# A seven-deep ring of weight pieces in the front of a streaming encoder layer, each piece made three steps ahead

## The chip, the core and the metric

The kernel runs on one core of a Trainium2 chip. The core's engines run side by side and meet at semaphores: TensorE (matmuls), VectorE, ScalarE, GpSimd (elementwise work and some transfers), and SyncE, whose queue issues most of the transfers between HBM and the core's memory (SBUF). The metric is the device time of one execution in microseconds (us). Several executions are timed, and one more fact comes from the profile: one execution recorded instruction by instruction.

## The reference

One layer of a hybrid encoder for 256 prompt tokens and 64 sample tokens, width 2048:

```
proj = rms_norm(x) @ w_in                 # columns: q | k | v | u, 1024 each
o    = differential attention of q, k, v  # 8 heads, block-causal, own and cached keys
s    = ssm(u)                             # 64 groups, 64 complex states each, a scan over time
s    = s * sigmoid(s @ w_glu + b_glu)
x    = x + concat(o, s) @ w_out
q2   = rms_norm(x) @ w_peer_q             # product keys, top 16 of 128*128 experts a head
x    = x + sum over the picked experts of gate * gelu(x . u_e) * v_e
```

Outputs are x for both token groups, the new keys and values, and the last states.

## The kernel before

All weights are float32 and are streamed from HBM in blocks of 128 x 2048 words into `ring`, which has four slots. TensorE multiplies in two parts: a quarter of a block (128 x 512, a *piece*) is split into a high half, rounded by ScalarE (`high_piece`, the copy of ring into `w_parts[:, q, 0, :]`), and a low half, the remainder, by VectorE (`front_low`, into `w_parts[:, q, 1, :]`; behind the front by GpSimd in `low_parts` or by VectorE in `low`). TensorE then takes three products for each output: high by high, high by low, low by high.

The *front* is the stretch up to the second norm: pieces p = 0 to 207, that is blocks 0 to 31 of w_in, 4 of w_glu and 16 of w_out (`B_PQ` = 52 blocks). Behind it come w_peer_q and the experts' two tables, about three quarters of the time.

Order is written out by hand. Each engine runs its own loop over p; in step p it takes its part of piece p and then the other work that is put at that p, such as normalisation, the state scan, or attention. For TensorE, pieces 0 to 31 are products that give u by channels (`input_columns`); pieces 32 to 127 give q, k, v by tokens (`token_rows`, three token tiles a piece, sixteen pieces for one group of 512 columns); pieces from 128 on are w_glu and w_out. Four semaphores tie the pieces together: `w_hi` counts high halves, `f_lo` low halves of the front, `w_used` pieces that TensorE is done with, and `slot0` to `slot3` blocks that have landed. SyncE loads block b once all low halves of block b - 4 are made. `w_parts` has four places, so before a high half is written, TensorE must have used the piece that was there:

```
if b:
    act.wait_ge(S["w_used"], 4 * b + q - 3)
```

Other work that matters here, by the step in which it stands:

- VectorE, step 17, `norm_columns`: a column of norm factors from PSUM (`rst`), which TensorE wants behind the first product of piece 16.
- VectorE, steps 16 to 37: powers of the state matrix, `weighted_inputs`, `inputs_out` (u out of PSUM; steps 20 to 23 and 34, 35). The count `u_out` reaches 8 at the end of step 35. TensorE's `own_kernels` (pairs 0 and 1 behind piece 36, two pairs a step after that) and SyncE's store of u to HBM wait for it; the store and the eight loads that bring u back stand in SyncE's queue ahead of the loads of blocks 13 and on.
- VectorE, steps 62 to 77: the scan over the states. Step 76 sets `hin`; ScalarE's step 78 then copies the states (`states_of`, two copies, `hci`), and VectorE's step 77 copies the other part (`hc`).
- ScalarE, steps 51, 67, 83, 99, 115, 131, `project_out(c, n)`: empties the PSUM banks of one group of sixteen pieces, tile by tile (`in_out`), ahead of that step's piece. The first piece of the next group but one, in `token_rows`, waits for it: piece 80 (c = 3) wants `in_out` 6, 7 and 8 for its three token tiles, and 7 comes from `project_out(2, 0)` in step 83.
- TensorE, pieces 80 to 111, `pair_outputs`: the outputs of the state part, which also wait for `hc` and `hci`.

Of the kernel before, what the change touches and what calls it, by code (L numbers as in the profile page):

```python
# [7 lines left out]
F32 = mybir.dt.float32  # L8
F32R = mybir.dt.float32r
# [4 lines left out]
ACT = mybir.ActivationFunctionType  # L14
AX = mybir.AxisListType

P = 128
# [5 lines left out]
DC = D // P  # L23
# [13 lines left out]
EPS = 1e-6  # L37
LAM_INIT = 0.8 - 0.6 * math.exp(-0.3 * 0)
SLOTS = 4
SECS = [48, 48, 32]  # L40
SECTIONS = len(SECS)
SEC_AT = [sum(SECS[:s]) for s in range(SECTIONS)]
# [15 lines left out]
B_PQ = B_OO + N_OUT // 2  # L58
# [28 lines left out]
def build(nc, io):  # L87
    ctx = ExitStack()

    def sb(name, shape, dt=F32):  # L90
        return ctx.enter_context(nc.sbuf_tensor(name, shape, dt))
# [4 lines left out]
    with ctx:  # L96

        ring = sb("ring", [P, SLOTS, BLOCK])
# [1 line left out]
        iota = sb("iota", [P, PK])[:, :]  # L100
        experts = sb("experts", [P, 29392])
        x_parts = sb("x_parts", [P, 2, DC, T], F32R)
        w_parts = sb("w_parts", [P, 4, 2, 512], F32R)
        with ExitStack() as front:
            small = front.enter_context(nc.sbuf_tensor("small", [P, 1024], F32))
        h_parts = sb("h_parts", [P, 2, 2, TP], F32R)
# [157 lines left out]
        S = {n: sem(n) for n in names}  # L264

        class Chain:
# [24 lines left out]
        S5IN = [(prm[:, 2, :], io["log_dt"]), (prm[:, 0, :], io["a_re"]), (prm[:, 1, :], io["a_im"])] + [  # L291
            (bcin[:, i, :], io[n]) for i, n in enumerate(("b_re", "b_im", "c_re", "c_im"))]
        ALL_CONSTS = 16 * len(CONSTS)

        def low_of(block):

# [234 lines left out]
        def _(act):  # L531
            act.dma_start(g1, io["norm1_g"]).then_inc(S["g1"], 16)
            def high_piece(b, q):

                if q == 0:
                    act.wait_ge(S[f"slot{b % SLOTS}"], 16 * (b // SLOTS + 1))
                if b:
                    act.wait_ge(S["w_used"], 4 * b + q - 3)
                act.activation(w_parts[:, q, 0, :], ring[:, b % SLOTS, 512 * q:512 * (q + 1)], ACT.Copy).then_inc(S["w_hi"], 1)  # L539

            def high(b):
                for q in range(4):
# [10 lines left out]
            def project_out(c, n):  # L553

                (t0, r), m = TILES[n], NT * c + n
                if c < 4:
                    dst = (q_tok, k_tok)[c // 2][0:r, n, 512 * (c % 2):512 * (c % 2) + 512]
                else:
                    dst = v_tok[c - 4][0:r, n, :]
                act.wait_ge(S["w_used"], 4 * (8 + 4 * c + 4))  # L560
                if c == 2 and n == 0:
                    act.wait_ge(S["hc"], 2)
                    act.wait_ge(S["h_out"], 32)
                if n < 2:
                    act.activation(dst, bank(m % 4), ACT.Copy, scale=rstd[:, n:n + 1]).then_inc(S["in_out"], 1)
                else:
                    act.activation(dst, psum[64:128, m % 4, :], ACT.Copy, scale=rstd[64:128, 2:3]).then_inc(S["in_out"], 1)
# [143 lines left out]
            for p in range(16, 4 * B_PQ + 1):  # L711
                b, q = divmod(p, 4)
                if p >= 51 and (p - 51) % 16 == 0 and p <= 131:
                    for n in range(NT):
                        project_out((p - 51) // 16, n)
                if p in (139, 147):
                    k0 = 4 * (p == 147)
                    for k in range(4):
                        gate_of_y(k0 + k)
                        if k:  # L720
                            s_high(k0 + k - 1)
                    s_high(k0 + 3)
                high_piece(b, q)
                if p == 28:
                    act.wait_ge(S["lam_e"], 1)
                    act.activation(lam2, lam2, ACT.Exp).then_inc(S["lam"], 1)
                if 0 <= p - F_AT - 3 < 16:
                    state_weights_out(p - F_AT - 3)
                if p == F_AT + 30:
                    for par in range(2):  # L730
                        act.wait_ge(S["hin"], 1)
                        act.activation(*states_of(1, par), ACT.Copy).then_inc(S["hci"], 1)
                for kind in range(2):
                    n, late = divmod(p - Q_NORM[kind], 3)
                    if 0 <= n < NT and late == 0:
                        squares(kind, n)
                    if 0 <= n < NT and late == 2:
                        head_std(NT * kind + n)
                for f in range(6):
                    if p == Y_FILLS[f]:  # L740
                        y_out(f)
                if p in (109, 116):
                    y_save(int(p == 116))
                if 0 <= p - QKT_AT - 4 < 6:
                    heads_T_out(2 * (p - QKT_AT - 4))
                    heads_T_out(2 * (p - QKT_AT - 4) + 1)
                if 120 <= p < 128:
                    y_high(p - 120)
                for u in range(NT * HEADS):
                    if p == unit_at(u) + 10:  # L750
                        values_out(u)
                    if p == unit_at(u) + 8:
                        weights_T_out(u)
                    if p == unit_at(u) + 4:
                        exponentials(u)
                for n in range(NT):
                    if p == O_NORM[n] + 2 - (n == 2):
                        output_std(n)
                for m in range(2 * NT):
                    if p == O_TURN[m] + 4 - (m >= 4):  # L760
                        o_high(m)
                if p >= 187 and (p - 187) % 8 < 4 and p < 187 + 24:
                    x2_square(4 * ((p - 187) // 8) + (p - 187) % 8)
                if p >= 192 and (p - 192) % 8 == 0:
                    x2_rows_out((p - 192) // 8)
                if 204 <= p < 208:
                    parts_high(p - 196)


            for p in range(4 * B_PQ + 1, 4 * B_PQ + 4):  # L770
                high_piece(*divmod(p, 4))
            for dc in range(8):
                parts_high(dc)
                if dc % 2:
# [87 lines left out]
            for s in range(SECTIONS):  # L862
# [47 lines left out]
                for k in range(n):  # L910
                    if k + 1 < n:
                        hidden_high(s, k + 1)
                    c = (SEC_AT[s] + k) // GI
# [18 lines left out]
        def _(dve):  # L932
            chain = Chain(dve, "dve")

            def tt(out, a, b, op):
                return dve.tensor_tensor(out, a, b, op)  # L936
# [5 lines left out]
            def front_low(p):  # L942
                b, q = divmod(p, 4)
                dve.wait_ge(S["w_hi"], p + 1)
                tt(w_parts[:, q, 1, :], ring[:, b % SLOTS, 512 * q:512 * (q + 1)], w_parts[:, q, 0, :].bitcast(F32),
                   ALU.subtract).then_inc(S["f_lo"], 1)

            def x_low(dc):
# [337 lines left out]
            for p in range(4 * B_PQ):  # L1286
# [4 lines left out]
                if p in (139, 147):  # L1291
# [3 lines left out]
                        gated(k0 + k)  # L1295
                        s_low(k0 + k - 1)
                    s_low(k0 + 3)
                front_low(p)
                if p == 4:
                    dve.wait_ge(S["s5exp"], 1)  # L1300
                    tt(mag, dt, are, ALU.mult).then_inc(S["s5dt"], 1)
# [314 lines left out]
        def _(pe):  # L1616
# [7 lines left out]
            def input_columns(b, dc, q, column):  # L1624

                c = slice(column, column + 128)
                pe.matmul(psum[:, b, 0:384], w_parts[:, q, 0, c], xd[:, dc, 0:384], start=dc == 0, stop=False)
                pe.matmul(psum[:, b, 0:TP], w_parts[:, q, 0, c], xd[:, dc, 384:640], start=False, stop=False)
                return pe.matmul(psum[:, b, 0:T], w_parts[:, q, 1, c], xd[:, dc, 0:T], start=False, stop=dc == DC - 1)
# [214 lines left out]
                ins.then_inc(S["x2_tr"], 1)  # L1844

            for p in range(4 * B_PQ):
                b, q = divmod(p, 4)
                pe.wait_ge(S["f_lo"], p + 1)
                if p < 32:
                    c, dc = divmod(p, DC)  # L1850
                    if c == 0:
                        pe.wait_ge(S["x_lo1"], 2 * dc + 2)
                    for k in range(4):
                        if p == DC and k == 0:
                            pe.wait_ge(S["rb"], 1)
                        if p == DC and k == 1:
                            pe.wait_ge(S["rst"], 1)
                        ins = input_columns(4 * c + k, dc, q, 128 * k)
                    ins.then_inc(S["w_used"], 1)
                elif b < N_IN:  # L1860
                    token_rows((p - 32) // DC, p % DC, q)
                elif b < B_OS:
                    c, dc = divmod(p - 4 * B_GLU, 8)
                    if c == 0:
                        pe.wait_ge(S["y_lo"], dc + 1)
                    gated_columns(c, dc, q)
                elif b < B_OO:
                    t, dc = divmod(p - 4 * B_OS, 8)
                    if t == 0:
                        pe.wait_ge(S["s_lo"], dc + 1)  # L1870
                    mixed_columns(t, 8 + dc, q)
                else:
                    t, dc = divmod(p - 4 * B_OO, 8)
                    if t == 0:
                        pe.wait_ge(S["o_lo"], 5 + dc // 4)
                    mixed_columns(4 + t, dc, q)

                if p in (4, 7, 10, 13):
                    norm_sums(p // 3 - 1, p // 3)
# [142 lines left out]
            for s in range(SECTIONS):  # L2022
                n = SECS[s]
                if s == 0:
                    for b in range(n):
# [3 lines left out]
                        if 1 <= b <= 4:  # L2029
                            if b >= 3:  # L2030
                                pe.wait_ge(S["xs_rows"], b - 2)
                            for k in range(4):
                                ins = pe.transpose(psum[0:T_SAMPLE, 2 + b % 2, 128 * k:128 * k + 128], xn2T[:, 4 * (b - 1) + k, T_PROMPT:T], ident[:, :])
# [99 lines left out]
```

## Time and profile before

| what | us |
|---|---|
| median of 3 runs | 2244.74 |
| the runs | 2241.02, 2245.45, 2244.74 |
| the profiled execution's own time | 2241.02 |
| its span, first to last instruction | 2239.2 |
| TensorE busy in the span | 2175.7 |
| VectorE busy in the span | 1693.8 |
| ScalarE busy in the span | 1115.6 |

The profile is of one execution. In its rows PE is TensorE, PEld its weight loads, DVE VectorE, ACT ScalarE, POOL GpSimd, SP SyncE. L936 is line 936 of the kernel; where a helper records every operation (L936 is `tt`), the names of the tiles tell them apart. A busy time says when an engine had an instruction in work; the idle time before an instruction is put down to the event that came last. Matmuls are pipelined: the span of one reaches into the next, so the pace of TensorE is read from the distance between two starts. PEclk is the clock that was granted to TensorE, 1.00 for 2.4 GHz; it has two levels, and a mean between 0.5 and 1 tells how long it was at the lower one.

### The profile page before, as it was taken

How to read it: one execution, taken by the hardware profiler on the slowest of the kernel's cores; microseconds unless marked ns; L12 is line 12 of the kernel's file. 1: busy time of each engine (PE TensorE's matmuls, PEld its weight loads, DVE VectorE, ACT ScalarE, POOL GpSimd, SP SyncE). 2: the span in 40 equal slices, each digit the busy share in tenths (PEclk: the TensorE clock that was granted, in tenths of full speed). 3: DMA queues.
4: the chain of work that ended last, by engine and by line, in shares of the span. 5: the costliest groups of instructions: out<-in, count | busy, mean ns of one | idle time of the engine just before them, and what ended most of it. 6: DMA issues, size and time to landing. Idle time of an engine off the chain costs nothing.

```text
span 2239.2 us, 34779 instructions
## 1 busy us (share of the span) xinstructions
PE 2175.7 (97%) x12708; PEld 1913.9 (85%) x12708; DVE 1693.8 (76%) x3039; ACT 1115.6 (50%) x2089; POOL 555.3 (25%) x451
## 2 busy tenths in 40 slices
PE   8898999899999999999999999999999999999998
PEld 7786887779899999999888888888888888888887
DVE  6968874665566884876688888787688888878966
ACT  5232445654544545555455544555555554555554
POOL 1013220000276897558111111111011111111100
PEclk9899999899999999999999999999999999999999
DMA  6543237223443555776899997888788898888864
GB/s 231 127 116 117 94 102 247 76 76 132 170 152 134 179 187 176 223 240 229 306 349 365 363 349 297 332 317 318 273 311 347 349 372 318 310 317 326 329 229 152
DMA packets 127302, 539.38 MB, mean 241 GB/s; under 512 B 27872, under 2 KB 62160, under 8 KB 66448
## 3 DMA queue, kind: packets, MB, share of 16 engines
q1 hardware_dynamic: 61888, 358.62, 45.0%
q0 software_dynamic: 20656, 141.68, 15.4%
q10 hardware_dynamic: 44640, 37.56, 5.4%
q8 instruction: 67, 1.10, 0.2%
q14 instruction: 51, 0.42, 0.1%
HBM read 507.02 MB, written 28.38 MB: 239 GB/s over the span
## 4 chain that ended last, share of the span: by engine, by line
PE 82%; DVE 12%; ACT 3%; issue 2%; DMA 0%; ACTq 0%; DVEq 0%; SPq 0%
PE psum L1985 10%; PE psum L2006 10%; PE psum L2008 10%; PE psum L2007 10%; PE psum L1620 8%; PE psum L1621 7%; PE psum L1622 7%; DVE experts L936 5%; PE psum L1986 5%; DVE w_parts L936 4%; PE psum L1960 3%; PE psum L1644 1%; PE psum L1646 1%; PE psum L1645 1%; ACT w_parts L539 1%
## 5 line engine op out<-in xcount | busy, mean ns | idle before, releaser
L539 ACT ACTIVATE w_parts<-ring 128x512 fp32r<-128x512 f32 x1296 | 806.7, 630 | 813.5 <-PE psum L2008 340.3
L936 DVE TENSOR_TENSOR w_parts<-ring,w_parts 128x512 fp32r<-128x512 f32 x1040 | 701.4, 692 | 373.8 <-ACT w_parts L539 367.9
L1985 PE MATMUL psum<-x_parts,w_parts 128*128 128x512 f32 x1280 | 453.6, 399 | 3.5 <-DVE w_parts L936 1.7
L1620 PE MATMUL psum<-x_parts,w_parts 128*128 128x256 f32 (+1 forms) x1344 | 410.5, 305 | 10.5 <-DVE experts L936 5.8
L2006 PE MATMUL psum<-w_parts,h_parts 128*128 128x512 f32 x1024 | 399.8, 390 | 3.7 <-DVE h_parts L936 2.7
L2007 PE MATMUL psum<-w_parts,h_parts 128*128 128x512 f32 x1024 | 398.9, 390 | 0.0
L2008 PE MATMUL psum<-w_parts,h_parts 128*128 128x512 f32 x1024 | 398.9, 390 | 0.0
L1621 PE MATMUL psum<-x_parts,w_parts 128*128 128x256 f32 (+1 forms) x1344 | 397.2, 296 | 0.0
L1622 PE MATMUL psum<-x_parts,w_parts 128*128 128x256 f32 (+1 forms) x1344 | 397.1, 295 | 0.0
L510 POOL TENSOR_TENSOR w_parts<-ring,w_parts 128x512 fp32r<-128x512 f32 x256 | 337.3, 1325 | 203.1 <-ACT w_parts L539 194.6
L1986 PE MATMUL psum<-x_parts,w_parts 128*128 128x256 f32 x1280 | 359.2, 281 | 0.0
L1985 PEld LDWEIGHTS psum<-x_parts,w_parts 128*128 128x128 f32 x1280 | 240.4, 188 | 67.0 <-DVE w_parts L936 7.7
L1620 PEld LDWEIGHTS psum<-x_parts,w_parts 128*128 128x128 f32 x1344 | 257.1, 191 | 17.5 <-issue 11.9
L1621 PEld LDWEIGHTS psum<-x_parts,w_parts 128*128 128x128 f32 x1344 | 257.7, 192 | 0.7
L1622 PEld LDWEIGHTS psum<-x_parts,w_parts 128*128 128x128 f32 x1344 | 257.3, 191 | 0.0
L1986 PEld LDWEIGHTS psum<-x_parts,w_parts 128*128 128x128 f32 x1280 | 241.8, 189 | 0.0
L2006 PEld LDWEIGHTS psum<-w_parts,h_parts 128*128 128x128 f32 x1024 | 192.6, 188 | 45.1 <-DVE w_parts L936 3.1
L2008 PEld LDWEIGHTS psum<-w_parts,h_parts 128*128 128x128 f32 x1024 | 192.6, 188 | 40.3
L2007 PEld LDWEIGHTS psum<-w_parts,h_parts 128*128 128x128 f32 x1024 | 192.7, 188 | 39.7
L527 POOL DMA_INDIRECT experts<-in_peer_v,experts x64 | 76.0, 1187 | 459.8 <-DVE experts L1553 376.9
L936 DVE TENSOR_TENSOR experts<-experts 128x256 f32<-128x256 f32 (+11 forms) x371 | 173.3, 479 | 14.6 <-ACT experts L849 6.5
L527 POOL DMA_INDIRECT experts<-in_peer_u_rows,experts x64 | 73.6, 1150 | 423.1 <-DVE experts L1548 422.2
(233 smaller groups left out, 2536.5 us busy)
## 6 DMA issues: line engine op xcount, KB each, us to landing
ring<-in_peer_u SPq DMA_DIRECT2D x128, 1024.0 KB, 4.8
ring<-in_peer_v SPq DMA_DIRECT2D x128, 1024.0 KB, 5.1
ring<-in_w_in SPq DMA_DIRECT2D x32, 1024.0 KB, 4.8
ring<-in_w_out SPq DMA_DIRECT2D x16, 1024.0 KB, 4.8
ring<-in_w_pq SPq DMA_DIRECT2D x16, 1024.0 KB, 4.8
g_tmp<-experts ACTq DMA_DIRECT2D x16, 1024.0 KB, 5.9
experts<-g_tmp ACTq DMA_DIRECT2D x16, 1024.0 KB, 8.1
experts<-in_xT SPq DMA_DIRECT2D x8, 640.0 KB, 9.3
```

The lines of the kernel that those rows point to most:

```text
L510: pool.tensor_tensor(w_parts[:, q, 1, :], ring[:, k, 512 * q:512 * (q + 1)], w_parts[:, q, 0, :].bitcast(F32), ALU.subtract).then_inc(S["w ...
L527: pool.indirect_dma_start(rows[b], None, table, bass.IndirectOffsetOnAxis(ap=ids[:, k:k + 1], axis=0)).then_inc(S[f"gr{b}"], 16)
L539: act.activation(w_parts[:, q, 0, :], ring[:, b % SLOTS, 512 * q:512 * (q + 1)], ACT.Copy).then_inc(S["w_hi"], 1)
L936: return dve.tensor_tensor(out, a, b, op)
L1620: pe.matmul(out, w_parts[:, q, 0, c], moving(0), start=start, stop=False)
L1621: pe.matmul(out, w_parts[:, q, 0, c], moving(1), start=False, stop=False)
L1622: return pe.matmul(out, w_parts[:, q, 1, c], moving(0), start=False, stop=stop)
L1985: pe.matmul(bank(b % 2), w_parts[:, q, 0, 128 * d:128 * d + 128], both_of(dc), start=dc == 0, stop=False)
L1986: ins = pe.matmul(bank(b % 2, TP), w_parts[:, q, 1, 128 * d:128 * d + 128], both_of(dc)[:, 0:TP], start=False, stop=dc == DC - 1)
L2006: pe.matmul(out, high, w_parts[:, q, 0, :], start=first, stop=False)
L2007: pe.matmul(out, high, w_parts[:, q, 1, :], start=False, stop=False)
L2008: ins = pe.matmul(out, low, w_parts[:, q, 0, :], start=False, stop=last)
```

## The change

`w_parts` gets seven places in the front instead of four. The 12 KB a partition that this takes come from the scratch in which GpSimd's transfers keep their descriptors: 4096 bytes instead of 16384. `piece_slot(p)` is the place of piece p: p modulo 7 in the front, p modulo 4 behind it. `slot_free(p)` is the count of used pieces at which that place is free. From step 16 on ScalarE and VectorE make both halves three pieces ahead of their step: step 16 makes pieces 16 to 19, step p makes piece p + 3. VectorE stops at piece 207, the last of the front; ScalarE goes on to 211, so that its separate loop for 209 to 211 falls away. `project_out(2, 0)` waits for `hci` as well.

```
-        w_parts = sb("w_parts", [P, 4, 2, 512], F32R)
+        w_parts = sb("w_parts", [P, PIECES, 2, 512], F32R)
...
+        def piece_slot(p):
+
+            return p % PIECES if p < 4 * B_PQ else p % 4
+
+        def slot_free(p):
+
+            if p < 4 * B_PQ:
+                return p - PIECES + 1
+            if p < 4 * B_PQ + 4:
+                return 1 + max(k for k in range(4 * B_PQ) if piece_slot(k) == p % 4)
+            return p - 3
...
-                if b:
-                    act.wait_ge(S["w_used"], 4 * b + q - 3)
-                act.activation(w_parts[:, q, 0, :], ring[:, b % SLOTS, 512 * q:512 * (q + 1)], ACT.Copy).then_inc(S["w_hi"], 1)
+                p = 4 * b + q
+                if slot_free(p) > 0:
+                    act.wait_ge(S["w_used"], slot_free(p))
+                act.activation(w_parts[:, piece_slot(p), 0, :], ring[:, b % SLOTS, 512 * q:512 * (q + 1)], ACT.Copy).then_inc(S["w_hi"], 1)
...
                 if c == 2 and n == 0:
                     act.wait_ge(S["hc"], 2)
+                    act.wait_ge(S["hci"], 2)
                     act.wait_ge(S["h_out"], 32)
...
-                high_piece(b, q)
+                for ahead in range(p if p == 16 else p + LEAD, min(p + LEAD, 4 * B_PQ + 3) + 1):
+                    high_piece(*divmod(ahead, 4))
...
-            for p in range(4 * B_PQ + 1, 4 * B_PQ + 4):
-                high_piece(*divmod(p, 4))
...
-                front_low(p)
+                if p < 16:
+                    front_low(p)
+                else:
+                    for ahead in range(p if p == 16 else p + LEAD, min(p + LEAD, 4 * B_PQ - 1) + 1):
+                        front_low(ahead)
...
-    nc = bacc.Bacc("TRN2", target_bir_lowering=False, num_devices=1)
+    nc = bacc.Bacc("TRN2", target_bir_lowering=False, num_devices=1, dynamic_dma_scratch_size=4096)
```

`PIECES` is 7 and `LEAD` is 3. `front_low` and TensorE's loop use `piece_slot(p)` in place of q; the rest of them is as before.

## Rows read from the trace of the kernel before

**Rows 1.** Windows: busy us (x instructions) by engine, then clock, DMA share, GB/s.
```profile
48.00:104.00 56.00, 43.99 (x246) 39.75 (x246) 53.73 (x126) 15.28 (x24) 0.00 (x0) 0.94 0.37 133
...
187.00:235.00 48.00, 38.93 (x173) 27.91 (x171) 42.58 (x128) 20.23 (x27) 22.02 (x23) 0.93 0.40 128
235.00:340.00 105.00, 104.14 (x543) 93.22 (x543) 81.14 (x119) 43.40 (x65) 29.45 (x19) 1.00 0.34 106
...
600.00:2239.00 1639.00, 1624.32 (x9405) 1436.12 (x9403) 1286.03 (x2173) 846.11 (x1557) 483.98 (x383) 1.00 0.75 282
```

**Rows 2.** TensorE's waits, 48 to 104 us: us in total, times, longest.
```profile
PE psum L1627 <- DVE w_parts L936: 6.3, 3, 4.5
PE psum L1644 <- DVE w_parts L936: 4.1, 4, 1.3
PE psum L1627 <- DVE small L1071: 1.3, 1, 1.3
```

**Rows 3.** TensorE's waits, 187 to 235 us.
```profile
PE psum L1644 <- DVE w_parts L936: 8.4, 8, 2.8
```

**Rows 4.** TensorE's waits, 235 to 600 us.
```profile
PE psum L1620 <- DVE experts L936: 5.8, 7, 1.4
...
PE psum L1644 <- DVE w_parts L936: 0.9, 1, 0.9
```

**Rows 5.** VectorE's timeline, 45 to 104 us: start, us, operation, [idle before].
```profile
50.74 0.15 DVE L1071 COPY small<-psum 128x3 f32<-128x3 f32 x1
...
73.94 1.89 DVE L936 TENSOR_TENSOR w_parts<-ring,w_parts 128x512 fp32r<-128x512 f32 x3
...
85.88 0.69 DVE L936 TENSOR_TENSOR w_parts<-ring,w_parts 128x512 fp32r<-128x512 f32 x1
...
98.39 0.28 DVE L936 TENSOR_TENSOR experts<-experts 128x64 f32<-128x64 f32 x1
```

**Rows 6.** TensorE's timeline, 68 to 116 us.
```profile
68.69 0.69 PE L1627 MATMUL psum<-x_parts,w_parts 128*128 128x384 f32 x1 [4.52 <-DVE w_parts L936]
...
101.22 0.30 PE L1676 MATMUL psum<-experts 128*128 128x32 f32 x2
...
103.52 0.50 PE L1644 MATMUL psum<-w_parts,x_parts 128*128 128x512 f32 x1 [1.33 <-DVE w_parts L936]
...
112.22 0.48 PE L1644 MATMUL psum<-w_parts,x_parts 128*128 128x512 f32 x1
...
114.94 0.48 PE L1644 MATMUL psum<-w_parts,x_parts 128*128 128x512 f32 x1
```

**Rows 7.** TensorE's timeline, 204 to 223 us.
```profile
204.50 0.79 PE L1644 MATMUL psum<-w_parts,x_parts 128*128 128x512 f32 x1 [2.77 <-DVE w_parts L936]
...
208.08 0.63 PE L1644 MATMUL psum<-w_parts,x_parts 128*128 128x512 f32 x1
...
210.22 0.55 PE L1646 MATMUL psum<-w_parts,x_parts 128*128 128x512 f32 x1
...
222.09 0.39 PE L1645 MATMUL psum<-w_parts,x_parts 128*128 128x512 f32 x1
222.32 0.39 PE L1646 MATMUL psum<-w_parts,x_parts 128*128 128x512 f32 x1
```

**Rows 8.** VectorE's timeline: the low half of step 77.
```profile
224.22 0.69 DVE L936 TENSOR_TENSOR w_parts<-ring,w_parts 128x512 fp32r<-128x512 f32 x1
```

**Rows 9.** ScalarE's timeline: the state copies, and project_out(2, 0) and (2, 1).
```profile
224.17 4.95 ACT L732 ACTIVATE experts<-experts 64x1280 f32<-64x1280 f32 x2 [3.28 <-DVEq L1361]
...
232.69 1.26 ACT L565 ACTIVATE experts<-psum,small 128x512 f32<-128x512 f32 x2 [0.41 <-PE psum L1650]
```

**Rows 10.** TensorE's timeline: the second token tile of piece 80.
```profile
233.44 0.50 PE L1644 MATMUL psum<-w_parts,x_parts 128*128 128x512 f32 x1
```

**Rows 11.** SyncE's queue behind the loads of u: start, us, what it issues.
```profile
113.89 25.87 SPq L359 DMA_DIRECT2D ring<-in_w_in  x4
```

**Rows 12.** The page's costliest groups: the gathers of GpSimd.
```profile
L527 POOL DMA_INDIRECT experts<-in_peer_v,experts x64 | 76.0, 1187 | 459.8 <-DVE experts L1553 376.9 <-DVE experts L1550 53.6 <-DVE experts L1548 19.2
```

More of the change, by code:

```diff
@@ L39 @@
 SLOTS = 4
+PIECES = 7
+LEAD = 3
 SECS = [48, 48, 32]
@@ L944, in front_low @@
                 dve.wait_ge(S["w_hi"], p + 1)
-                tt(w_parts[:, q, 1, :], ring[:, b % SLOTS, 512 * q:512 * (q + 1)], w_parts[:, q, 0, :].bitcast(F32),
+                tt(w_parts[:, piece_slot(p), 1, :], ring[:, b % SLOTS, 512 * q:512 * (q + 1)], w_parts[:, piece_slot(p), 0, :].bitcast(F32),
                    ALU.subtract).then_inc(S["f_lo"], 1)
@@ L1846, in _ @@
             for p in range(4 * B_PQ):
-                b, q = divmod(p, 4)
+                b, w = p // 4, piece_slot(p)
                 pe.wait_ge(S["f_lo"], p + 1)
@@ L1857, in _ @@
                             pe.wait_ge(S["rst"], 1)
-                        ins = input_columns(4 * c + k, dc, q, 128 * k)
+                        ins = input_columns(4 * c + k, dc, w, 128 * k)
                     ins.then_inc(S["w_used"], 1)
                 elif b < N_IN:
-                    token_rows((p - 32) // DC, p % DC, q)
+                    token_rows((p - 32) // DC, p % DC, w)
                 elif b < B_OS:
@@ L1865, in _ @@
                         pe.wait_ge(S["y_lo"], dc + 1)
-                    gated_columns(c, dc, q)
+                    gated_columns(c, dc, w)
                 elif b < B_OO:
@@ L1870, in _ @@
                         pe.wait_ge(S["s_lo"], dc + 1)
-                    mixed_columns(t, 8 + dc, q)
+                    mixed_columns(t, 8 + dc, w)
                 else:
@@ L1875, in _ @@
                         pe.wait_ge(S["o_lo"], 5 + dc // 4)
-                    mixed_columns(4 + t, dc, q)
+                    mixed_columns(4 + t, dc, w)
                 if p in (4, 7, 10, 13):
```

## The prediction

> **What bounds the kernel now.** I read the windows first. From 600 us to the end TensorE is busy 1624.32 of 1639 us at full clock, and nothing of the change runs there; so the question is the front, and there only where TensorE stands still. Two stretches stand out in [rows 1]: 48 to 104 us (TensorE 43.99 of 56, VectorE 53.73 of 56, clock 0.94) and 187 to 235 us (38.93 of 48, VectorE 42.58, clock 0.93). Between 235 and 340 us TensorE is busy 104.14 of 105.
>
> Then the waits of TensorE: in the first stretch 6.3 + 4.1 us for pieces (VectorE's low halves), in the second 8.4 us, after that 0.9 us [rows 2 to 4]. That is 19.7 us in 16 waits, the most that a deeper ring could give back directly. What else TensorE waits for in the front is not a piece.
>
> Then the timelines: what else does VectorE or ScalarE hand over in these stretches, and when? That decides what is left.
>
> **What the change moves.** No instruction is added or taken away but one wait. Before, ScalarE's step p makes piece p once TensorE has used w_used = p - 3 pieces. After, step p makes piece p + 3, whose slot was last held by piece p - 4: again w_used = p - 3. So each step of ScalarE and VectorE starts at the same place behind TensorE as before, and everything else in it (inputs_out, weighted_inputs, project_out, residual) comes no earlier. Only the pieces come three steps earlier. A wait for a piece can go; it can come back at the next thing that is not a piece. I look for that thing in both stretches.
>
> *Fill, step 16.* VectorE makes four pieces instead of one. Three in a row take 1.89 us and one 0.69 [rows 5], so 0.60 each: 1.8 us, at a time when VectorE has no idle to hide it (53.73 of 56). All else that it does up to step 35 is 1.8 us later. First the norm column (50.74), for which TensorE already waits 1.3 us [rows 2, 5]: 3.1 us after. It is paid out of later waits, as follows.
>
> *Stretch 1, pieces 16 to 38.* Piece p is now ready at the old start of step p - 3, plus 1.8, plus 0.69. The last one that holds TensorE up is 34: step 31 starts at 85.88, so 88.4 [rows 5]. Pieces 35 and 36 come at least as fast as TensorE uses them, 8 products of 0.23 us (222.09 to 222.32) or 1.84 us a piece [rows 7], so piece 36 is done at 88.4 + 3 x 1.84 = 93.9. But behind piece 36 stands own_kernels(0), which waits for u_out = 8, the last inputs_out of VectorE's step 35: 98.39 + 0.28 = 98.67 before [rows 5], 100.5 after. TensorE began own_kernels(0) at 101.22 before [rows 6]. Gain 0.7 us, and the waits have become one of 6.6 us. The wait for piece 37 (1.33) then goes, since that piece is ready.
>
> *The clock in stretch 1.* Steps 37 and 38 took 112.22 - 103.52 = 8.70 us before; a step at full clock takes 114.94 - 112.22 = 2.72 us [rows 6]. So 3.26 us were lost to the half clock (1.2 GHz instead of 2.4). After, TensorE stands still for 6.6 us. Both single idles of that kind in the trace, 4.52 us before 68.69 and 2.77 us before 204.50, left it at half clock [rows 6, 7]. From 204.50 a piece takes 208.08 - 204.50 = 3.58 us, and the pitch of 0.43 ends at 210.22, 5.7 us after TensorE resumed; 5.7 x (1 - 1.84 / 3.58) = 2.8 us lost [rows 7]. I take 2.8 for the new idle. Its bounds are 0 (clock kept) and 5.6 (twice as long). Stretch 1: 0.7 + 1.33 + 3.26 - 2.8 = 2.5 us gained. TensorE is then the bound up to piece 64, and everything behind it moves with it.
>
> *Stretch 2, pieces 64 to 80.* VectorE computes the states; the three pieces are already ahead, so it does the same work in the same time. All 8 waits of pieces 68 to 79 (8.4 us) go or shrink. But piece 80 is the first of its group of 16: its second token tile goes to a bank that project_out(2, 0) must empty first, in ScalarE's step 83. ScalarE gets there only after the state copies of step 78 (4.95 us from 224.17, when VectorE's step 76 releases them), three pieces, squares and one more piece. Before, project_out started at 232.69 after a wait of 0.41 us for TensorE [rows 9], and the tile at 233.44 [rows 10]. After, that 0.41 us is all that can be gained: ScalarE's own work ends at 232.28. TensorE has piece 80 at 224.22 + 0.69 = 224.9 [rows 8], does one tile (3 x 0.23) and stands still from 225.6 to 233.0, 7.4 us. By the same rows as in stretch 1 it resumes at half clock: 2.8 us lost, where before no product behind it was slow (clock 1.00 from 235 on [rows 1]). Stretch 2: 0.4 - 2.8 = -2.4 us. Without the clock, +0.4.
>
> *Behind it.* TensorE is the bound to 340 us [rows 1] but for one late piece, 0.9 us [rows 4]; three pieces in hand take that: +0.9.
>
> *Edits at nothing.* The new wait for hci in project_out: ScalarE's own copies, ended at 224.17 + 4.95 = 229.12 [rows 9], with 3.2 us of its own work in between; uncovered it would cost at most that queue's order, which is unchanged. From 340 to 600 us TensorE waits for no piece but scores, exponentials and residuals [rows 4], whose steps keep their place; an effect of either sign would be a change of those, and I see none. The ring's loads wait for pieces that are three earlier and are wanted three earlier. One exception: the store of u and the loads behind it on SP's queue come 1.8 us later, so the next ring load issues at 113.89 + 1.8 = 115.7 [rows 11]; ScalarE wants it at step 49, when piece 45 is used, 112.22 + 7 x 2.72 - 2.5 = 128.8 [rows 6]. Hidden by 13 us less the landing. Pieces 208 to 211 wait for one piece less than before, which no wait of TensorE shows as useful: 0, at most 0.7. Addresses move by 12 KB; no row bears on that, I take 0.
>
> *Descriptor scratch.* It shrinks from 16 to 4 KB. Only GpSimd's transfers can feel it, above all 128 gathers. A gather's instruction takes 1187 ns, and GpSimd is idle 459.8 / 64 = 7.2 us ahead of each, waiting for VectorE [rows 12]. So a lengthening under 7.2 us costs nothing.
>
> **Sum.** 2.5 - 2.4 + 0.9 = 1.0 us less. The profiled execution took 2241.02 us (span 2239.2 and 1.8 around it), so 2240.0; the median of the three runs lies 3.72 us above that execution, so 2243.7 for a median.
>
> **Rivals.**
> 1. *The clock holds.* Everything as above, but neither new idle leaves TensorE at half clock: 5.3 + 0.4 + 0.9 = 6.6 us gained, 2238.1. For it: only two idles of this kind are in these rows. Against: both, of 2.77 and 4.52 us, were followed by the low clock, and the new ones are longer. The Trainium skill ("TensorE: Matmul & The Clock Gate", Why this matters for your kernels) says that a longer idle gap between bursts of matmuls sends the clock back to half. By that rule this rival has no chance and its share goes to the forecast; the trace agrees at 68.69 and 204.50, but I leave the share as the two rows give it.
> 2. *The waits simply go.* All 16 piece waits vanish and nothing takes their place: 19.7 - 1.8 for the fill = 17.9 us, 2226.8. For it: the waits are named as piece waits. Against: u_out and in_out stand within 0.7 and 0.4 us of where TensorE is now.
> 3. *Slower: the clock stays low longer.* Place: behind own_kernels(0) and behind piece 80. If each new idle costs twice what the old one did, 5.6 us, stretch 1 gives -0.3, stretch 2 -5.2, and with +0.9 the kernel is 4.6 us slower, 2249.3. It decides from 3.3 us a site on (5.3 + 0.4 + 0.9 = 2 x 3.3); below that the kernel is faster or even. Against: the one low stretch that these rows follow to its end was over 5.7 us after TensorE resumed.
> 4. *The scratch throttles the gathers.* Above 7.2 us per gather each further us costs 128 us: 2373 for one. No row speaks for it. The Trainium skill ("Debugging Trainium Hangs", Descriptor Overflow) says that a Pool queue with more descriptors than its carve-out holds hangs. By that rule there is no slow case in between and this rival has no chance; no run here shows it.
>
> **How the numbers follow.** Runs of the kernel lie between 2241.02 and 2245.45, so 0.2% (4.5 us) is about what can be told from no change. Forecast 0.64, rival 1 0.18, rival 2 0.06, rival 3 0.09, rival 4 0.03. Faster by over 0.2%: rivals 1 and 2, 0.24. Slower: rival 4 and half of rival 3, which lies on the bound, 0.08. The rest, 0.68, is no change. The range reaches from rival 1 less 2 us of the runs' spread to rival 3: 2236 to 2249.
>
> **What would show it.** Right: waits of TensorE for w_parts in 48 to 235 us fall from 18.8 us to some 10 or less (those near pieces 28, 34 and 75 to 80 stay), and two new long ones appear: before own_kernels (about 6.6 us, released by VectorE's inputs_out) and at the second tile of piece 80 (about 7 us, released by ScalarE's project_out), each followed by products at a pitch of 0.43 us. VectorE's busy time in the front is unchanged; the norm column comes 1.8 us later. Wrong: own_kernels(0) starting well before 100 us, project_out(2, 0) well before 232 us, full pitch after the idles, or any longer stretch after 600 us.

## The result, and the profile after

The changed kernel is slower: 2250.52 us (median of 10 runs, 2249.08 to 2253.86) against 2241.31 us (10 runs of the kernel before, 2239.46 to 2247.14), a ratio of 1.0041 with a 95% interval of 1.0033 to 1.0049. The forecast was 2243.7 us and no change, its range 2236 to 2249. It stood on a median of three runs, 2244.74 us, which ten runs put at 2241.31: what has to be explained is +9.2 us where -1.0 was forecast. The profiled execution of the changed kernel has a span of 2249.0 us.

Windows of the kernel after, columns as in [rows 1]: busy us (x instructions) of PE, PEld, DVE, ACT, POOL, then clock, DMA share, GB/s.

```profile
48.00:104.00 56.00, 44.18 (x250) 40.53 (x250) 53.76 (x127) 15.95 (x26) 0.00 (x0) 0.92 0.37 134
...
100.00:110.00 10.00, 9.17 (x30) 7.92 (x31) 9.86 (x14) 0.63 (x1) 0.00 (x0) 0.50 0.67 106
110.00:120.00 10.00, 10.00 (x55) 8.70 (x54) 8.70 (x10) 1.89 (x3) 0.00 (x0) 0.91 1.60 85
...
230.00:240.00 10.00, 6.86 (x20) 5.80 (x21) 8.43 (x14) 7.92 (x12) 0.00 (x0) 0.50 0.29 106
240.00:250.00 10.00, 10.00 (x52) 8.93 (x51) 8.64 (x16) 2.95 (x5) 1.66 (x2) 0.92 0.31 105
340.00:350.00 10.00, 5.14 (x29) 4.12 (x27) 1.29 (x2) 2.15 (x5) 0.00 (x0) 0.87 1.04 277
350.00:360.00 10.00, 10.00 (x48) 8.01 (x46) 2.77 (x4) 6.81 (x15) 0.77 (x1) 0.79 0.50 173
```

In these windows TensorE is in three places at its lower level, 1.2 GHz, for some of the time or all of it: around 105, 235 and 350 us. TensorE's waits in 48 to 104, in 187 to 240 and in 340 to 360 us say what stands ahead of each (us in total, times, longest):

```profile
PE psum L1695 <- DVE experts L951: 6.3, 1, 6.3
PE psum L1646 <- DVE small L1086: 3.1, 1, 3.1
PE psum L1646 <- DVE w_parts L951: 1.3, 1, 1.3
PE psum L1663 <- DVE w_parts L951: 0.8, 1, 0.8
...
PE psum L1663 <- ACT experts L581: 7.6, 2, 7.0
PE psum L1663 <- DVE w_parts L951: 5.0, 4, 1.4
...
PE psum L1757 <- ACT experts L631: 4.9, 1, 4.9
```

L1695 is own_kernels(0), L1663 with ACT is the token tile behind project_out. These are the two new idles of the forecast (6.6 and 7.4 us there). The third, L1757, is not in the forecast. TensorE's timeline shows the pace behind each idle:

```profile
94.13 0.39 PE L1669 MATMUL psum<-w_parts,x_parts 128*128 128x512 f32 x1
100.83 0.63 PE L1695 MATMUL psum<-experts 128*128 128x32 f32 x2 [6.31 <-DVE experts L951]
...
111.52 0.57 PE L1696 MATMUL psum<-experts 128*128 128x32 f32 x2
111.92 0.39 PE L1695 MATMUL psum<-experts 128*128 128x32 f32 x2
...
233.14 0.79 PE L1663 MATMUL psum<-w_parts,x_parts 128*128 128x512 f32 x1 [7.00 <-ACT experts L581]
...
241.26 0.59 PE L1742 MATMUL psum<-experts 128*128 128x80 f32 x2
...
349.62 1.94 PE L1757 MATMUL psum<-ident,experts 128*128 128x128 f32 x8 [4.86 <-ACT experts L631]
...
353.92 0.55 PE L1668 MATMUL psum<-w_parts,x_parts 128*128 128x512 f32 x1
```

The rows with a first duration of 0.5 to 0.6 us are the last slow ones: TensorE ran at half pace for 111.9 - 100.8 = 11.1 us behind the first idle, 241.7 - 233.1 = 8.5 us behind the second, 354.3 - 349.6 = 4.7 us behind the third. The forecast had 5.7 us for each of the first two [rows 7]. Windows laid on the lower level itself (columns as above) show that the clock fell while TensorE still stood:

```profile
98.20:111.90 13.70, 11.07 (x36) 9.53 (x37) 13.46 (x20) 1.06 (x2) 0.00 (x0) 0.50 0.71 89
228.00:241.60 13.60, 8.46 (x27) 7.21 (x27) 10.25 (x20) 10.53 (x15) 0.00 (x0) 0.50 0.21 78
```

Both are almost equally long. Of the first, 2.6 us lie in the idle, of the second 5.1 us; so the longer idle has the shorter slow stretch behind it.

The whole difference lies in the front: from the start of piece 207 to the end the profiled execution takes 1642.8 us, before 1643.6. The table takes from the two timelines of TensorE when it starts pieces 16, 64, 84, 116, 120 and 207, and gives by how much each stretch between them became longer (+) or shorter (-) than before, in us. A stretch is free of what happened ahead of it. (In the runs further down, the part behind piece 207 goes from 1642.7 to 1647.1 us, and differs by 3.1 us between runs 1 and 5, whose edits are alike. So the price of an edit is read from the ratios, and the stretches tell where it arises.)

| pieces | what lies there | forecast | after |
|---|---|---|---|
| 16 to 64 | fill, own_kernels(0), first clock | -2.5 | -0.1 |
| 64 to 84 | states, piece 80, second clock | +2.4 | +2.8 |
| 84 to 116 | the late piece at 90 | -0.9 | -1.1 |
| 116 to 120 | head transposes behind y_save | 0 | +6.6 |
| 120 to 207 | w_glu, attention, w_out | 0 | +2.1 |
| sum | | -1.0 | +10.2 |

### The profile page after: what moved, and what is told of

Read it like the earlier page. It is cut to its first block, busy times and chain, and to the rows that moved or that the text cites. A ratio compares the mean times of both kernels' runs of the same rounds, so it can differ in the third digit from the quotient of the medians.

```text
span 2249.0 us, 34779 instructions
## 1 busy us (share of the span) xinstructions
PE 2177.2 (97%) x12708; PEld 1918.0 (85%) x12708; DVE 1694.4 (75%) x3039; ACT 1114.7 (50%) x2089; POOL 552.4 (25%) x451
## 4 chain that ended last, share of the span: by engine, by line
PE 84%; DVE 11%; ACT 3%; issue 1%; ACTq 0%; DMA 0%; DVEq 0%; SPq 0%
PE psum L2004 10%; PE psum L2025 10%; PE psum L2027 10%; PE psum L2026 10%; PE psum L1639 8%; PE psum L1640 8%; PE psum L1641 8%; PE psum L2005 5%; DVE experts L951 4%; DVE w_parts L951 3%; PE psum L1979 3%; PE psum L1663 2%; PE psum L1665 1%; PE psum L1664 1%; ACT w_parts L554 1%
```

## The third idle, read from the traces

Two names that the prediction did not touch. *y_save(0)* and *y_save(1)*, in ScalarE's steps 109 and 116, store the state part's output to HBM: eight transfers each, issued from ScalarE's own queue. *heads_T_out(0)* empties the first bank of transposed heads, and TensorE wants that bank again for heads_T(4), L1757 behind piece 116. ScalarE's timeline before (ACTq: its queue issues, eight in a row):

```profile
318.57 5.53 ACTq L602 DMA_DIRECT2D y_tmp<-experts  x8
...
335.60 5.88 ACTq L602 DMA_DIRECT2D y_tmp<-experts  x8
```

SyncE's timeline before:

```profile
344.92 0.33 SPq L359 DMA_DIRECT2D ring<-in_w_glu  x1
345.36 1.72 SPq L385 DMA_DIRECT2D out_k_all<-experts  x3
```

ScalarE's timeline after:

```profile
320.41 7.31 ACTq L618 DMA_DIRECT2D y_tmp<-experts  x8
...
337.44 10.30 ACTq L618 DMA_DIRECT2D y_tmp<-experts  x8
347.85 1.15 ACT L554 ACTIVATE w_parts<-ring 128x512 fp32r<-128x512 f32 x2 [9.92 <-issue]
348.90 1.06 ACT L631 ACTIVATE experts<-psum 128x512 f32<-128x512 f32 x2
```

SyncE's timeline after:

```profile
338.68 0.33 SPq L373 DMA_DIRECT2D ring<-in_w_glu  x1
339.12 2.32 SPq L399 DMA_DIRECT2D out_k_all<-experts  x3
```

The load of block 33 waits for the low half of piece 119. Before, ScalarE made that piece's high half behind y_save(1), so the load and the three k_all stores in SyncE's queue behind it came at 344.92, when y_save(1) had been issued (341.48). After, step 116 makes piece 119 first and then turns to y_save(1): the load comes at 338.68, amid the eight transfers, and the stores with it. y_save(1) holds ScalarE for 10.30 us, not 5.88; two pieces later comes heads_T_out(0), and TensorE has waited 4.86 us. So far this is a reading of two traces; the experiments test it.

## Experiments

Theory: the slowdown is two terms, the half clock behind the two idles (under-sized in the forecast) and the collision at y_save (missed). Rivals: the descriptor scratch or the moved addresses make y_save slow; the idles and late inputs themselves set the time, whatever the clock. Each ratio is against runs of the kernel before on the same chip. Where an expectation says heads_T(0), read heads_T(4), which waits for heads_T_out(0).

**1. Block 33's load and the stores behind y_save(1).**

```diff
             for b in range(N_GLU):
+                if b == 1:
+                    sp.wait_ge(S["y_sv1"], 16 * STEP)
                 load("w_glu", b, B_GLU + b)
```

> The changed kernel with one added wait: SyncE issues the load of block 33 (w_glu, b = 1) only when y_save(1) has landed, so this load and the three k_all stores queued behind it come after y_save as they did before the change. Theory (collision on the way of y_save): y_save(1) on ScalarE takes some 5.9 us again and not 10.3, TensorE's wait of 4.9 us before heads_T(0) falls below 0.5 us, the half clock behind it goes, and the kernel is some 6 us faster than the changed one: about 3.8 us (0.17%) slower than before. Rival (y_save is slow from the smaller descriptor scratch or the moved addresses): y_save(1) stays near 10 us and the time stays 9 us above before.

Measured: ratio 1.0011 (1.0001 to 1.0021). ScalarE's timeline of this run:

```profile
320.13 7.30 ACTq L620 DMA_DIRECT2D y_tmp<-experts  x8
...
337.16 5.00 ACTq L620 DMA_DIRECT2D y_tmp<-experts  x8
```

y_save(1) takes 5.00 us, TensorE's wait at the transposes is gone, and pieces 116 to 120 go from +6.6 to -0.6 us. The collision is shown, and its price: 1.0041 - 1.0011 = 0.30%, 6.7 us. y_save(0), which this edit leaves alone, stays at 7.30. No run was aimed at it. In all seven traces with the lead SyncE issues a load of the ring 0.6 us into it (at 320.99 after) and it takes 7.3 to 7.6 us; before, that load comes at 326.13, behind it. Run 2 has 6.84 us with no load amid it, so this need not be all.

**2. The small scratch alone.**

```diff
-    nc = bacc.Bacc("TRN2", target_bir_lowering=False, num_devices=1)
+    nc = bacc.Bacc("TRN2", target_bir_lowering=False, num_devices=1, dynamic_dma_scratch_size=4096)
```

> The kernel before with the smaller descriptor scratch alone (no deeper ring; the freed 12 KB stay unused). Theory: the scratch is no part of the loss, the time is that of before within 0.1%, and y_save(1) takes some 5.9 us. Rival (scratch): slower by 0.2 to 0.4%, with the gathers or y_save longer.

Measured: 0.9998 (0.9989 to 1.0008). The scratch costs nothing that shows, and y_save(1) takes 5.69 us. One window of this run is worth a row, since this kernel has the order of work of before:

```profile
100.00:110.00 10.00, 8.34 (x48) 7.22 (x48) 9.90 (x11) 2.02 (x4) 0.00 (x0) 1.00 1.05 186
```

The clock is 1.00 where the profiled execution of before had the half pitch that [rows 6] show behind 103.52. Pieces 16 to 64 took 3.2 us less here. So the 3.26 us of that term were lost in the one execution that was profiled; the same order of work does not always lose them (nor did run 6).

**3. TensorE kept busy in the two idles.** Extra matmuls whose results are overwritten:

```diff
+            def keep_clock(b, n):
+                for _ in range(n):
+                    pe.matmul(bank(b), xd[:, 0, 0:128], xd[:, 0, 0:512], start=True, stop=True)
...
                     m = NT * c + n
+                    if c == 3 and dc == 0 and n == 1:
+                        keep_clock(7, 28)
...
                 if gp == 0:
+                    pe.wait_ge(S["u_out"], 4)
+                    keep_clock(3, 26)
                     pe.wait_ge(S["u_out"], 8)
```

> The changed kernel with extra matmuls whose results are overwritten, in the two new idles of TensorE: 26 ahead of own_kernels(0), 28 ahead of the second token tile of piece 80 (0.23 us each at full clock, so 6.0 and 6.4 us in idles of 6.3 and 7.0 us). Theory (the half clock behind each new idle is the mis-sized term): both stretches at 1.2 GHz, each some 13 us long, go; piece 39 starts some 5 us earlier and piece 84 some 10 us earlier than in the changed kernel; the collision at y_save remains, so about 8 to 10 us faster than the changed kernel, 0 to 1 us off before. Rival (the idles themselves or the late inputs set the time, and the clock is only recorded low): less than 3 us gained on the changed kernel.

Measured: 1.0014 (1.0005 to 1.0022), so 0.27% or 6.0 us faster than the changed kernel, below the 8 to 10 expected. Two windows of this run:

```profile
100.00:110.00 10.00, 9.53 (x59) 8.42 (x59) 9.90 (x12) 1.89 (x3) 0.00 (x0) 1.00 0.94 123
...
230.00:240.00 10.00, 10.00 (x55) 9.01 (x55) 9.46 (x18) 5.60 (x9) 0.21 (x1) 1.00 0.26 89
```

Both stretches are at 1.00. Pieces 16 to 64 go from -0.1 to -5.3 us, pieces 64 to 84 from +2.8 to -0.3: the low clock cost 5.1 and 3.1 us. The second is less than half of its 8.5 slow microseconds: at full pace TensorE waits 1.4 us in all for project_out's next tiles in this run, where after it waited 7.6 - 7.0 = 0.6. The rival, that the idles and late inputs set the time whatever the clock, allowed a gain of less than 3 us and is out. The collision is still there (+7.6 us) and costs 1 us more than after.

**4. Both edits.**

> Both edits together: the load of block 33 behind y_save(1), and the extra matmuls in the two idles. Theory: the two losses add, so some 14 to 16 us faster than the changed kernel and 5 to 7 us (0.2 to 0.3%) faster than before. Rival (one loss hides the other, for example a front that arrives earlier meets y_save's transfers at another place): no more gain than the better of the two alone.

Measured: 0.9975 (0.9966 to 0.9984), 2235.57 us against 2239.78 us, and 0.66% or 15 us under the changed kernel. The two losses are separate and add: 0.30 and 0.27% alone, 0.66% together, where each ratio is good to about 0.1%.

**5. The stores alone behind y_save(1).** As 1, with the wait between the load and the stores.

```diff
                 load("w_glu", b, B_GLU + b)
                 if b == 1:
+                    sp.wait_ge(S["y_sv1"], 16 * STEP)
                     sp.wait_ge(S["q_ok"], NT)
```

> The changed kernel with the wait for y_save(1) put behind the load of block 33 and ahead of the three k_all stores: the load still falls amid y_save, the stores no longer do. If the stores are what slows y_save(1): it takes some 6 us, TensorE's wait before heads_T(0) goes, and the time is that of the run with both behind y_save, about 0.1% over before. If the load is: y_save(1) stays near 10 us, the wait near 4.9 us, and the time near 0.4% over before. If each does a part: in between, with y_save(1) at 7 to 9 us.

Measured: 1.0018 (1.0007 to 1.0029). ScalarE's timeline of this run:

```profile
336.59 7.11 ACTq L619 DMA_DIRECT2D y_tmp<-experts  x8
```

SyncE's timeline of this run:

```profile
337.83 0.33 SPq L373 DMA_DIRECT2D ring<-in_w_glu  x1
...
346.68 1.66 SPq L400 DMA_DIRECT2D out_k_all<-experts  x3
```

Each does a part: 5.00 us with neither amid y_save(1), 7.11 with the load, 10.30 with both. Pieces 116 to 120 are at +1.3 us, so most of the 6.6 came with the stores on top of the load. (The profiled execution, 2242.97 us, is one of the faster ones of this run, whose median is 2244.07.)

**6. Seven slots, no lead.**

```diff
-LEAD = 3
+LEAD = 0
...
-                for ahead in range(p if p == 16 else p + LEAD, min(p + LEAD, 4 * B_PQ + 3) + 1):
+                for ahead in range(p, (4 * B_PQ + 3 if p == 4 * B_PQ else p) + 1):
```

> The changed kernel with LEAD = 0: seven slots, but ScalarE and VectorE make piece p in step p again, so ScalarE's steps may run up to six pieces behind TensorE's use and no fill is made. Theory (it is the lead that merges the waits, and VectorE's order of work sets when pieces come): TensorE's waits for w_parts in 48 to 104 and 187 to 235 us are within 2 us of those of before, y_save(1) is near 5.9 us, and the time is within 0.2% of before. Rival (the depth alone lets ScalarE's steps run ahead and brings the long idles with it): idles over 5 us ahead of own_kernels(0) or piece 80 and slower by 0.3% or more; or, the other way, faster by 0.2% or more because project_out comes earlier.

Measured: 1.0006 (0.9996 to 1.0016). TensorE's waits in 48 to 610 us:

```profile
PE psum L1663 <- DVE w_parts L951: 14.6, 14, 2.7
...
PE psum L1646 <- DVE w_parts L951: 5.0, 2, 4.1
```

That is 19.6 us of waits for pieces, as in [rows 2 to 4] (19.7), and y_save(1) takes 6.16 us. Depth alone changes nothing that can be told from noise: the pieces come as late as before, when VectorE's order of work gets to them. What the change does, good and bad, comes with the lead, for which the depth is needed.

**7. Half of the extra matmuls.** As 4, with 13 and 14 in the place of 26 and 28.

> As the run with both edits, but with 13 and 14 extra matmuls and not 26 and 28, so that an idle of some 3 to 4 us is left behind them at each of the two places. Theory (the two rows of before, where idles of 2.77 and 4.52 us left TensorE at half clock, hold here too): both stretches at 1.2 GHz come back at least in part, TensorE's granted clock in 100 to 120 and 220 to 250 us falls below 0.9, and the kernel is 4 to 8 us slower than with all the fillers, near the run with the load behind y_save alone (0.1% over before). Rival (only the long idles of 6 to 7 us do it): the clock stays at 1.00 there and the time is that of the run with all the fillers, 0.25% under before.

Measured: 1.0004 (0.9994 to 1.0014), 0.29% or 6.5 us slower than 4. TensorE's timeline of this run (L1705 is own_kernels(0)):

```profile
93.87 3.11 PE L1654 MATMUL psum<-x_parts 128*128 128x512 f32 x13
100.35 0.41 PE L1705 MATMUL psum<-experts 128*128 128x32 f32 x2 [3.38 <-DVE experts L953]
...
104.14 0.57 PE L1676 MATMUL psum<-w_parts,x_parts 128*128 128x512 f32 x1
104.55 0.40 PE L1677 MATMUL psum<-w_parts,x_parts 128*128 128x512 f32 x1
...
229.27 0.79 PE L1671 MATMUL psum<-w_parts,x_parts 128*128 128x512 f32 x1 [4.03 <-ACT experts L583]
...
237.40 0.54 PE L1752 MATMUL psum<-experts 128*128 128x80 f32 x2
```

The theory holds: idles of 3.38 and 4.03 us still left TensorE at 1.2 GHz. One sign of it failed: the mean clock of 100 to 120 us is 0.92 (0.83, then 1.00) and not below 0.9; that of 220 to 250 is 0.83. The sizes differ: behind the first it was slow for some 3.5 us (101.1 to 104.5), which cost 5.3 - 3.7 = 1.6 us; behind the second for some 8.4 us (to 237.7), as long as after an idle of 7.00, and pieces 64 to 84 are at +2.9 us, about as after (+2.8). Shortening an idle is no safe way to shorten what follows.

**8. project_out(2, *) three steps earlier.** As 4, with 14 extra matmuls ahead of piece 80's second tile and

```diff
-                if p >= 51 and (p - 51) % 16 == 0 and p <= 131:
+                if p >= 51 and (p - 51) % 16 == 0 and p <= 131 and p != 83 or p == 80:
                     for n in range(NT):
-                        project_out((p - 51) // 16, n)
+                        project_out(2 if p == 80 else (p - 51) // 16, n)
```

> As the run with both edits, with project_out(2, 0 to 2) moved from ScalarE's step 83 to the head of step 80, right behind the state copies and ahead of three pieces and one squares (3.2 us of ScalarE's work), and 14 extra matmuls ahead of the second tile of piece 80 in the place of 28. Theory (at piece 80 TensorE waits for ScalarE's own work in front of project_out): piece 84 starts some 3 us earlier than in the run with both edits, and the kernel is 2 to 3 us faster than that one, some 0.35 to 0.4% under before. Rival (something behind it takes the gain: the store of the states that project_out(2, 0) waits for, the pieces 83 to 85 now made later, or a later wait): within 1 us of the run with both edits.

Measured: 0.9956 (0.9939 to 0.9973), 2232.11 us against 2240.10. ScalarE's timeline of this run:

```profile
219.22 5.05 ACT L751 ACTIVATE experts<-experts 64x1280 f32<-64x1280 f32 x2 [13.52 <-DVEq L1382]
224.30 0.63 ACT L556 ACTIVATE w_parts<-ring 128x512 fp32r<-128x512 f32 x1
224.95 1.27 ACT L583 ACTIVATE experts<-psum,small 128x512 f32<-128x512 f32 x2
```

TensorE's timeline of this run:

```profile
220.82 3.36 PE L1654 MATMUL psum<-x_parts 128*128 128x512 f32 x14
225.69 0.50 PE L1671 MATMUL psum<-w_parts,x_parts 128*128 128x512 f32 x1 [1.51 <-ACT experts L583]
```

project_out(2, 0) now starts one piece behind the state copies. Pieces 64 to 84 go from -0.3 (run 4) to -2.8 us, and nothing behind takes it back. In run 4 the bound at piece 80 was indeed ScalarE's own work ahead of project_out. This is the fastest version tried, 0.44% under the kernel before. Against run 4, whose interval overlaps this one, the stretch gives 2.5 us to this edit; another 1.1 us lie in pieces 120 to 207 and are not put down to it (see Open, below).

The stretches of TensorE in all runs, against the profiled execution before, in us:

| run | 16 to 64 | 64 to 84 | 84 to 116 | 116 to 120 | 120 to 207 |
|---|---|---|---|---|---|
| after | -0.1 | +2.8 | -1.1 | +6.6 | +2.1 |
| 1 load and stores late | -0.1 | +2.8 | -1.1 | -0.6 | +2.7 |
| 2 scratch alone | -3.2 | 0.0 | +1.2 | -0.2 | +0.6 |
| 3 clock kept | -5.3 | -0.3 | -1.1 | +7.6 | +2.5 |
| 4 both | -5.3 | -0.3 | -1.1 | -0.3 | +1.6 |
| 5 stores late | -0.3 | +2.8 | -1.1 | +1.3 | +0.6 |
| 6 no lead | -3.2 | 0.0 | 0.0 | +0.3 | -0.5 |
| 7 half the extra matmuls | -3.7 | +2.9 | -1.1 | -0.6 | +2.7 |
| 8 project_out earlier | -5.3 | -2.8 | -1.1 | -0.6 | +0.5 |

## Why the prediction was wrong

**Right: which waits merge, and where.** The fill costs 1.8 us (the norm column waits 3.1 us, as worked out). TensorE's waits for pieces in 48 to 235 us fall from 18.8 to 7.1 us (1.3, 0.8 and 5.0; "some 10 or less" was forecast), and the two new waits stand where they were put: before own_kernels(0), 6.3 us for 6.6, and before the second tile of piece 80, 7.0 for 7.4, released by the instructions that were named. The late piece at 90 gave 1.1 us for 0.9. Rival 2 (the waits simply go) is out.

**Right: the terms without the clock.** With the clock held (run 4) the three stretches up to piece 116 give -5.3, -0.3 and -1.1 us; rival 1's sum had 5.3, 0.4 and 0.9. The agreement of the first is in part luck: it is against an execution that had itself lost 3.26 us there; where it had not, as in run 2, the lead gives 2.1 us (-5.3 against -3.2).

**Wrong in size: "I take 2.8 for the new idle."** It measured 5.1 and 3.1 us (run 3 against after). The step took the slow stretch behind an idle of 2.77 us [rows 7] for one behind 6.31 us, where TensorE was slow for 11.1 us and not 5.7. It was the only stretch that the rows follow to its end, and the two new idles were known to be longer. The trace before had one more, 5.3 us (68.69 to 73.97) behind the idle of 4.52 us, which would not have raised the price. Rival 3 had this mechanism at 5.6 us a site and the right threshold: 5.1 + 3.1 = 8.2 exceeds its 6.6, so at piece 116 the kernel stands slower, +1.5 us since piece 16. The Trainium skill ("TensorE: Matmul & The Clock Gate", Why this matters for your kernels) left rival 1 no chance, and the trace agrees: 0.50 in 100 to 110 and in 230 to 240 us.

**Wrong: "The ring's loads wait for pieces that are three earlier and are wanted three earlier", costed at nothing.** It looked at when a load is wanted, not at what else is on the transfer engines when it comes, nor at what stands in SyncE's queue behind it. Three steps earlier was the other side of y_save(1). What it left out cost 6.7 us (run 1), more than the error in the clock (2.3 and 0.3 us), and it carried the kernel over the bound: without it (run 1) the ratio is 1.0011, no change by the forecast's own 0.2%. The same paragraph's "From 340 to 600 us ... I see none" fell with it. The Trainium skill ("DMA: Bandwidth & Descriptors", Issuing engines are not separate DMA queues) says that transfers started from SyncE, ScalarE and GpSimd run on the same engines and interleave; runs 1 and 5 agree, 5.00, 7.11 and 10.30 us for the same eight transfers.

**Right: descriptor scratch and addresses at nothing.** Run 2 has the small scratch alone (0.9998), run 6 the small scratch and the moved addresses (1.0006); rival 4 is out. (The 7.2 us of idle ahead of a gather hold for the 64 of peer_v; the 64 of peer_u have 423.1 / 64 = 6.6.)

**Open.** Pieces 120 to 207 are +2.1 us after, between +0.5 and +2.7 in the runs with the lead, and -0.5 and +0.6 without it (runs 6 and 2). The starts of the pieces put almost all of it in two places. Pieces 128 to 131 take 16.7 us after and 15.2 before, though TensorE's idles there are the same, 1.11 us and then 1.73 us ahead of attention's scores; what differs is how long the lower clock lasts. TensorE's timeline and a window, before and after:

```profile
380.09 0.43 PE L1774 MATMUL psum<-experts 64*128 64x64 f32 x2 [1.73 <-ACT experts L626]
...
380.00:385.00 5.00, 4.91 (x24) 4.59 (x24) 1.29 (x3) 1.47 (x7) 0.00 (x0) 0.66 0.97 331
```

```profile
388.45 0.69 PE L1793 MATMUL psum<-experts 64*128 64x64 f32 x2 [1.73 <-ACT experts L642]
...
388.00:393.00 5.00, 4.55 (x17) 4.08 (x18) 1.29 (x3) 1.73 (x8) 0.00 (x0) 0.54 0.96 327
```

The next 5 us are at 1.00 before and at 0.78 after. The runs fall into two groups here: 16.3 to 16.7 us after and in runs 1, 3, 4 and 7, 15.2 to 15.3 before and in runs 2, 5, 6 and 8. Runs 5 and 8 have the lead, so the lead alone does not decide it; whether it makes the long case likelier, one trace a run does not tell. The other 0.7 us are in pieces 136 to 139, where a wait for attention's exponentials is 2.24 us after and 1.03 before; it is as long (2.25) in runs 2 and 6, without the lead, so it is not of the lead.

## What to carry to other kernels

A buffer that is filled further ahead moves more than its own waits: list what its earlier release sets free on every queue (here a load and three stores behind it), and see which transfers of other engines run at that moment, above all those that an engine issues between its own computations. Short waits that merge into one long wait cost TensorE's clock as well, so after gathering waits either fill the gap with work or bring forward, by as many steps as the lead, the work that now stands last (project_out here). When the price for a stall's aftermath comes from one stall in one execution, it is one draw and no bound: TensorE was slow for 5.7 us behind 2.77 us of idle, for 5.3 behind 4.52, for 11.1 behind 6.31. Let the range reach to where twice the price leads, as this one did; what was missing from it was the second term, at y_save.

## What was unexpected of the hardware

TensorE's slow stretch is not a fixed price for an idle. Behind 6.31 us of idle it stayed at 1.2 GHz for 11.1 us, behind 7.00 for 8.5, behind 4.86 for 4.7, behind 4.03 for 8.4, behind 3.38 for 3.5; the order of the lengths is not the order of the idles. Part of that is when the clock falls: of 13.7 and 13.6 us at the lower level, 2.6 and 5.1 us lay in the idle. Nor is the same idle always followed by the same: pieces 128 to 131, with the same idles in all ten traces, took 15.2 to 15.3 us in five of them and 16.3 to 16.7 in the others. And ScalarE, which only issues transfers in y_save, was held by eight of them for 4.94 (run 8) to 10.70 us (run 3), longer the more SyncE had in flight (runs 1 and 5), with single issues of up to 3.75 us after, against 1.10 before.
